# Turning the first attention's probabilities in TensorE's transpose mode instead of by a float32 matmul with the identity

## The chip, the core and the metric

The kernel runs on one core of one Trainium2 chip, as one program: one launch computes the whole function. The metric is the device time of that core in microseconds (us), the median over runs. A core has five engines that run their own instruction streams and wait for each other by semaphores: TensorE (PE in the profile; its weight loads are shown apart as PEld), VectorE (DVE), ScalarE (ACT), GpSimd (POOL) and SyncE (SP), which issues most of the transfers.

## The reference

Two blocks follow each other, on 512 latent tokens (and 256 context tokens in the first block) of 1,024 features. The first block has two layers: windowed attention with grouped keys and a sink, then a gated linear attention, each followed by a multilayer perceptron, all under modulation. The second block is a relative-position attention beside a state-space branch, then a mixture of experts. The change concerns the first layer's attention alone:

```python
def softmax_with_sink(s, sink):
    sk = sink.astype(jnp.float32)[None, :, :, None, None]
    m = jnp.maximum(jnp.max(s, axis=-1, keepdims=True), sk)
    e = jnp.exp(s - m)
    return e / (jnp.sum(e, axis=-1, keepdims=True) + jnp.exp(sk - m))

def attend_block(args):
    q, k, v, blk = args
    key_pos = blk * ATTN_BLOCK - ATTN_BLOCK + jnp.arange(n_loc)
    ok = in_window & ((key_pos >= 0) & (key_pos < L))[None, :]
    s_lat = jnp.einsum('bqhgd,bkhd->bhgqk', q, k).astype(jnp.float32)
    s_lat = jnp.where(ok, s_lat, NEG_INF)
    s_ctx = jnp.einsum('bqhgd,bkhd->bhgqk', q, k_ctx).astype(jnp.float32)
    p = softmax_with_sink(jnp.concatenate([s_lat, s_ctx], axis=-1), sink_g).astype(v.dtype)
    return (jnp.einsum('bhgqk,bkhd->bqhgd', p[..., :n_loc], v)
            + jnp.einsum('bhgqk,bkhd->bqhgd', p[..., n_loc:], v_ctx))
```

There are 16 query heads of 64 features in 4 groups, each group with one head of keys and values. A block of 128 latent queries sees the keys of its own block and of its neighbours (in a band of 128) and all 256 context keys; the 256 context queries see the context keys alone.

## The kernel before

All engines follow one fixed program, written out by hand; there is no scheduler. Weights come as a stream of tiles of 128 x 1,024 float32 from SyncE's queue into a ring of four buffers (`RAW`). A matrix product in nearly full precision is made of three matmuls on rounded parts (float32r): operands are split into a high and a low part, and `three` (L394 to L398) adds low x high, high x high and high x low in PSUM. ScalarE makes the high part (L380), VectorE the low part (L389).

The first attention is the stage from 216.4 to 588.7 us. Its work list, `heads_of_blocks`, has 96 entries, in this order: 4 groups, in each 6 blocks of 128 queries (4 latent, 2 context), in each 4 heads. An entry has `near`, the tiles of latent keys that the block sees (2, 3, 3, 2 for the latent blocks, none for the context blocks), and 2 context tiles. So a head works on 4, 5, 5, 4, 2 or 2 tiles of 128 keys. The text calls the blocks with 4 or 5 tiles long and those with 2 tiles short.

TensorE does for entry `aa`, one after the other:
- `transposes` (L726 to L735): it waits for ScalarE's exponentials of this entry and for the low parts of the entry before (`turned_low`), and turns the probabilities tile by tile, so that keys lie on the partitions. The stationary operand is the tile of `PB` (the profile calls it by the buffer it lies in, TQ), the moving operand is the identity (CONST), the output lies in `XP`.
- `keep_clock` (L444 to L447) with `STEP_FILL` = 1: one 128 x 512 matmul whose result nobody reads.
- `scores` of entry `aa + 2`: L715 to L717 on the near keys, with 64 rows, L719 and L722 add the band, then `three` (L396 to L398) on the context keys.
- `weighted_values` of entry `aa - 1`: L745, L747, L749. For the first head of a block it also waits until the outputs of the block before that are scaled (L1706).
- behind the second head of a block `out_turned` (L758) of the block before: two turns of the scaled output, by `pe.transpose`.

ScalarE takes for each entry the exponential of the next one (L1177), then copies the turned probabilities as high parts (`turned_high`, L1186) and, once a block, the turned outputs (L1192). VectorE makes the low parts (`turned_low`, L1685), the row maxima of entry `aa + 2` (L1671, L1675), scales a finished block (L1693 to L1706), splits its turned output (L1711), and in between, for three heads of four, computes one product of the modulation vector (`mod_stream`, L456), 64 in this stage. The region of `XP` that takes the turned probabilities is single: the turns of an entry wait until the low parts of the one before are made.

`pe.transpose` is used in three other places: for the block outputs (L758), in the gated linear attention (L844) and for the probabilities of the second attention (L971).

Of the kernel before, what the change touches and what calls it, by code (L numbers as in the profile page):

```python
# [22 lines left out]
P = 128  # L23
# [159 lines left out]
def backbone_kernel(nc, a, out_d):  # L183
# [3 lines left out]
    with ctx:  # L187
        sem_cache = {}

        def sem(name):  # L190
            if name not in sem_cache:
                sem_cache[name] = ctx.enter_context(nc.semaphore(name))
            return sem_cache[name]
# [26 lines left out]
        IDENT, ONES, SWAP, HALVES = (CONST[:, i * P:(i + 1) * P] for i in range(4))  # L220
# [102 lines left out]
        XPF = XP[:, :, :].rearrange("p b n -> p (b n)")  # L323
# [5 lines left out]
        PB = TQ  # L329
# [32 lines left out]
        def bank(at):  # L362
            return at.n % BANKS
# [30 lines left out]
        def three(pe, out, ah, al, bh, bl, first, last):  # L394

            pe.matmul(out, al, bh, start=first, stop=False)  # L396
            pe.matmul(out, ah, bh, start=False, stop=False)  # L397
            return pe.matmul(out, ah, bl, start=False, stop=last)  # L398
# [281 lines left out]
        def _(pe):  # L680
# [45 lines left out]
            def transposes(aa, near):  # L726

                p, n = aa % 2, len(near) + 2
                pe.wait_ge(sem("exponentials"), aa + 1)
                if aa:  # L730
                    pe.wait_ge(sem("turned_low"), aa)
                for i in range(n):
                    to = 512 + (i - len(near)) * P
                    last = pe.matmul(XPF[:, to:to + P], PB[:, p, i * P:(i + 1) * P], IDENT, start=True, stop=True)  # L734
                last.then_inc(sem("transposed"), 1)  # L735

            def weighted_values(aa, g, b, hh, near):
# [30 lines left out]
            for aa, g, b, hh, near in work:  # L768
                transposes(aa, near)
                if aa + 2 < len(work):  # L770
                    keep_clock(pe, STEP_FILL, DP[:, 2 * (aa % 2), :])
                    scores(*work[aa + 2])
                if aa:
                    weighted_values(*work[aa - 1])
                blk = aa // GROUP
                if hh == 1 and blk:
                    out_turned(blk - 1)
# [37 lines left out]
            for c, (a0, b0) in enumerate(c768):  # L815
                for k in range(KT):
                    if c == 0:
                        norm_ready("pre2", T)(pe, k)
                    last = three(pe, XP[0:64, c, 0:384], WDH[:, k // 4, (k % 4) * 64:(k % 4 + 1) * 64], WDL[:, k // 4, (k % 4) * 64:(k % 4 + 1) * 64],
                                 HH[:, k, a0:b0], HL[:, k, a0:b0], k == 0, k == KT - 1)  # L820
# [86 lines left out]
            for h in range(GLA_HEADS):  # L907
# [17 lines left out]
                for v in range(2):  # L925
                    pe.wait_ge(sem("out_squared"), 2 * h + v + 1)
                    last = pe.matmul(XP[:, 0, :], ONES, TQ[:, v, 0:LAT], start=(v == 0), stop=(v == 1))
# [113 lines left out]
            def ZT(x, k):  # L1041
                return x[:, 2 * k:2 * k + 2, LAT:T]

            for t in range(2):
                w = at.d % WRING
                tile_begin(pe, at)
                for jj in range(2):
                    group_begin(pe, at)
                    for k in range(4):
                        if t == 0 and jj == 0:  # L1050
                            pe.wait_ge(sem("z_low"), k + 1)
                        kk = (4 * jj + k) * P
                        last = three(pe, DP[:, bank(at), :].rearrange("p (a n) -> p a n", a=2), WH[:, w, kk:kk + P],
                                     WL[:, w, kk:kk + P], ZT(AH, k), ZT(AL, k), k == 0, k == 3)
# [19 lines left out]
            for m in range(4):  # L1074
                for k in range(KT):
                    if m == 0:
                        norm_ready("ffn", LAT)(pe, k)
                        pe.wait_ge(sem("router_split"), 2)
                    last = three(pe, XP[:, 0, m * 20:(m + 1) * 20], HH[:, k, m * P:(m + 1) * P], HL[:, k, m * P:(m + 1) * P],
                                 RWH[:, k * 20:(k + 1) * 20], RWL[:, k * 20:(k + 1) * 20], k == 0, k == KT - 1)  # L1080
            last.then_inc(sem("router_made"), 1)
            pe.wait_ge(sem("expert_low"), 1)
            for g in range(EXPERT_GROUPS):
                for m in range(4):
                    last = pe.transpose(XP[0:4, g, m * P:(m + 1) * P], GTS[:, m, 4 * g:4 * g + 4], IDENT)
# [1300 lines left out]
```

## Time and profile before

| | us |
|---|---|
| median of three runs | 3479.77 |
| lowest and highest | 3477.26, 3495.88 |
| profiled execution: span from the first to the last instruction | 3475.3 |
| TensorE matmul busy | 3052.2 |
| TensorE weight loads busy | 2523.9 |
| VectorE busy | 1751.9 |
| ScalarE busy | 1081.9 |
| first attention, first turn to last output turn | 372.3 |

The profile comes from one execution. It gives a span and not a time of its own; the span lies 2.0 us below the lowest and 4.5 us below the median of the three times. Busy times of one engine are sums over its instructions; those of TensorE overlap, since a matmul is drawn with its whole latency while the next one already runs. The granted clock (PEclk) is a share of 2.4 GHz: 1.00 is 2.4 GHz and 0.50 is 1.2 GHz. Over the span it is 0.891; over the first attention 0.86. In the chain of waits the pieces of a line are merged: a piece has its start, its length and how many instructions it holds.

### The profile page before, as it was taken

How to read it: one execution, taken by the hardware profiler on the slowest of the kernel's cores; microseconds unless marked ns; L12 is line 12 of the kernel's file. 1: busy time of each engine (PE TensorE's matmuls, PEld its weight loads, DVE VectorE, ACT ScalarE, POOL GpSimd, SP SyncE). 2: the span in 40 equal slices, each digit the busy share in tenths (PEclk: the TensorE clock that was granted, in tenths of full speed). 3: DMA queues.
4: the chain of work that ended last, by engine and by line, in shares of the span. 5: the costliest groups of instructions: out<-in, count | busy, mean ns of one | idle time of the engine just before them, and what ended most of it. 6: DMA issues, size and time to landing. Idle time of an engine off the chain costs nothing.

```text
span 3475.3 us, 38477 instructions
## 1 busy us (share of the span) xinstructions
PE 3052.2 (88%) x14418; PEld 2523.9 (73%) x14418; DVE 1751.9 (50%) x2824; ACT 1081.9 (31%) x1673; POOL 172.2 (5%) x151
## 2 busy tenths in 40 slices
PE   1999999879999979888987999887767697999999
PEld 0988887779999957777765888564444376888887
DVE  8456776264654654434425444423388853444433
ACT  2332333331221232322234222334343222222222
POOL 0000000000000000000000000000165300000000
PEclk6996899989999988877798999977687897999999
DMA  5111111123322310100011222111011121222222
GB/s 182 55 37 43 55 54 40 41 78 104 125 105 97 133 43 25 34 33 15 30 59 57 97 96 97 67 49 37 28 49 51 34 89 42 92 96 91 97 91 97
DMA packets 68016, 238.18 MB, mean 69 GB/s; under 512 B 7680, under 2 KB 8192, under 8 KB 67776
## 3 DMA queue, kind: packets, MB, share of 16 engines
q1 hardware_dynamic: 64224, 229.23, 19.7%
q10 hardware_dynamic: 3680, 7.42, 0.7%
q8 instruction: 74, 1.21, 0.2%
q14 instruction: 38, 0.31, 0.0%
HBM read 234.52 MB, written 2.10 MB: 68 GB/s over the span
## 4 chain that ended last, share of the span: by engine, by line
PE 79%; DVE 15%; ACT 3%; issue 2%; POOL 0%; DMA 0%; ACTq 0%; DVEq 0%
PE DP L396 20%; PE DP L398 19%; PE DP L397 19%; PE XP L734 3%; PE XP L1029 2%; DVE PR L2113 2%; PE XP L873 2%; DVE MPROD L456 2%; PE DP L447 1%; DVE TQ L2109 1%; PE XP L509 1%; DVE TQ L536 1%; DVE PR L2103 1%; DVE HL L525 1%; PE DP L893 1%
## 5 line engine op out<-in xcount | busy, mean ns | idle before, releaser
L396 PE MATMUL DP<-HH,WL 128*128 128x512 f32 (+1 forms) x1920 | 745.6, 388 | 129.8 <-DVE WL L389 84.3
L397 PE MATMUL DP<-HH,WH 128*128 128x512 f32 (+1 forms) x1920 | 717.0, 373 | 0.0
L398 PE MATMUL DP<-HL,WH 128*128 128x512 f32 (+1 forms) x1920 | 716.1, 373 | 0.0
L389 DVE TENSOR_TENSOR WL<-RAW,WH 128x1024 fp32r<-128x1024 f32 x327 | 400.5, 1225 | 391.2 <-ACT WH L380 381.4
L396 PEld LDWEIGHTS DP<-HH,WL 128*128 128x128 f32 x1920 | 371.8, 194 | 201.9 <-DVE WL L389 90.3
L396 PE MATMUL DP<-AH,WL 128*128 128x384 f32 (+1 forms) x1296 | 476.8, 368 | 18.5 <-DVE AL L2140 11.1
L380 ACT ACTIVATE WH<-RAW 128x1024 fp32r<-128x1024 f32 x327 | 343.6, 1051 | 467.0 <-PE DP L398 406.3
L398 PE MATMUL DP<-AL,WH 128*128 128x384 f32 (+1 forms) x1296 | 471.8, 364 | 0.0
L397 PE MATMUL DP<-AH,WH 128*128 128x384 f32 (+1 forms) x1296 | 471.6, 364 | 0.0
L397 PEld LDWEIGHTS DP<-HH,WH 128*128 128x128 f32 x1920 | 370.5, 193 | 58.5 <-issue 14.3
L398 PEld LDWEIGHTS DP<-HL,WH 128*128 128x128 f32 x1920 | 369.0, 192 | 47.3
L396 PEld LDWEIGHTS DP<-AH,WL 128*128 128x128 f32 x1296 | 245.2, 189 | 49.2 <-issue 17.2
L397 PEld LDWEIGHTS DP<-AH,WH 128*128 128x128 f32 x1296 | 245.3, 189 | 28.1 <-issue 1.4
L398 PEld LDWEIGHTS DP<-AL,WH 128*128 128x128 f32 x1296 | 245.0, 189 | 26.1
L456 DVE SCALAR_TENSOR_TENSOR MPROD<-RAW,COND 128x1024 f32<-128x1024 f32 x192 | 234.2, 1220 | 6.1 <-DVE MPROD L456 3.8
L509 PE MATMUL XP<-TQ,CONST 128*128 128x384 f32 (+1 forms) x240 | 105.5, 580 | 50.7 <-ACT TQ L503 50.5
L1029 PE MATMUL XP<-PR,TQ 128*128 128x512 f32 x64 | 59.1, 1078 | 76.2 <-DVE PR L2116 76.2
L734 PE MATMUL XP<-CONST,TQ 128*128 128x128 f32 x704 | 112.9, 308 | 6.2 <-DVE HL L1685 5.1
L509 PEld LDWEIGHTS XP<-TQ,CONST 128*128 128x128 f32 x240 | 46.9, 208 | 96.9 <-ACT TQ L503 59.6
L396 PE MATMUL DP<-WH,HL 128*128 128x256 f32 x304 | 94.5, 311 | 23.3 <-issue 23.3
L1177 ACT ACTIVATE TQ<-DP,ST 128x512 f32<-128x512 f32 (+2 forms) x96 | 62.5, 651 | 151.5 <-DVE ST L1675 151.4
L734 PEld LDWEIGHTS XP<-CONST,TQ 128*128 128x128 f32 x704 | 99.8, 217 | 8.0 <-issue 5.3
(319 smaller groups left out, 3899.8 us busy)
## 6 DMA issues: line engine op xcount, KB each, us to landing
RAW<-in_stream SPq DMA_DIRECT2D x423, 512.0 KB, 3.5
MATS<-in_ssm ACTq DMA_DIRECT2D x16, 256.0 KB, 2.6
X<-in_x SPq DMA_DIRECT2D x8, 384.0 KB, 6.9
BW<-in_rel ACTq DMA_DIRECT2D x4, 512.0 KB, 3.6
out<-X SPq DMA_DIRECT2D x8, 256.0 KB, 2.6
COND<-in_cond SPq DMA_DIRECT2D x1, 1024.0 KB, 5.0
CONST<-in_const SPq DMA_DIRECT2D x1, 256.0 KB, 4.9
COS<-in_rope SPq DMA_DIRECT2D x1, 256.0 KB, 11.7
```

The costliest lines, as they stand in the source:

```text
L380: act.activation(WH[:, nxt.d % WRING, :], RAW[:, nxt.u % RING, :], ACT.Copy).then_inc(hi_done, 1)
L389: dve.tensor_tensor(WL[:, w, :], RAW[:, nxt.u % RING, :], WH[:, w, :].bitcast(F32), ALU.subtract).then_inc(raw_done[nxt.u % RING], 1)
L396: pe.matmul(out, al, bh, start=first, stop=False)
L397: pe.matmul(out, ah, bh, start=False, stop=False)
L398: return pe.matmul(out, ah, bl, start=False, stop=last)
L456: dve.scalar_tensor_tensor(MPROD[:, :], RAW[:, at.u % RING, :], 1.0, COND[:, s, :], ALU.mult, ALU.mult, accum_out=MODT[:, col, s:s + 1]).t ...
L509: last = pe.matmul(XP[:, c, 0:b0 - a0], ONES, TQ[:, k % 2, a0:b0], start=(k == 0), stop=(k == tiles - 1))
L734: last = pe.matmul(XPF[:, to:to + P], PB[:, p, i * P:(i + 1) * P], IDENT, start=True, stop=True)
L873: pe.matmul(XP[:, 2 + c % 2, 0:GLA_DV], KE[rows, m, :], VT[rows, m, :], start=True, stop=True).then_inc(sem("update_made"), 1)
L1029: last = pe.matmul(XP[:, 2 + t % 2, :], CM(k), PR[:, k, :], start=(j == 0 and q == 0), stop=(j == 3 and q == 1))
L1177: act.activation(PB[:, p, 0:n], DPF[:, p * 1024 + 768 - n:p * 1024 + 768], ACT.Exp, bias=ST[:, q, 1, hh:hh + 1], accum_out=ST[:, q, 2, hh: ...
L2113: dve.tensor_tensor(PR[:, k, :], TQ[:, z, 0:LAT], q, ALU.mult).then_inc(sem("ssm_products"), 1)
```

## The change

The turns of the probabilities are issued by `pe.transpose` instead of `pe.matmul`. Operands, output, waits and signals stay the same, and so does the place of every instruction on every engine.

```diff
                 for i in range(n):
                     to = 512 + (i - len(near)) * P
-                    last = pe.matmul(XPF[:, to:to + P], PB[:, p, i * P:(i + 1) * P], IDENT, start=True, stop=True)
+                    last = pe.transpose(XPF[:, to:to + P], PB[:, p, i * P:(i + 1) * P], IDENT)
                 last.then_inc(sem("transposed"), 1)
```

## Rows read from the trace of the kernel before

**Rows 1.** The page: busy time of each engine, and the chain's shares
```profile
PE 3052.2 (88%) x14418; PEld 2523.9 (73%) x14418; DVE 1751.9 (50%) x2824; ACT 1081.9 (31%) x1673; POOL 172.2 (5%) x151
...
PE 79%; DVE 15%; ACT 3%; issue 2%; POOL 0%; DMA 0%; ACTq 0%; DVEq 0%
```

**Rows 2.** Stretches of the first attention: start:end, length, busy (instructions), PEclk, DMA share, GB/s
```profile
216.40:277.90 61.50, 61.21 (x414) 51.26 (x415) 45.47 (x91) 24.48 (x55) 0.00 (x0) 1.00 0.13 44
277.90:289.80 11.90, 10.45 (x68) 8.27 (x67) 10.94 (x31) 4.57 (x17) 0.00 (x0) 1.00 0.25 83
289.80:347.80 58.00, 58.00 (x213) 47.94 (x213) 28.87 (x66) 14.30 (x35) 0.00 (x0) 0.50 0.09 29
395.60:426.30 30.70, 30.70 (x113) 24.93 (x113) 17.77 (x43) 8.58 (x25) 0.00 (x0) 0.50 0.16 51
494.60:508.20 13.60, 13.60 (x51) 10.93 (x50) 7.84 (x17) 3.86 (x11) 0.00 (x0) 0.50 0.18 56
568.60:588.70 20.10, 15.76 (x104) 12.67 (x103) 12.39 (x41) 7.11 (x26) 0.00 (x0) 0.95 0.00 1
```

The busy times stand in the order PE, PEld, DVE, ACT, POOL.

**Rows 3.** Groups by line, 216 to 590 us: busy us, mean ns, idle before
```profile
L734 PE MATMUL XP<-CONST,TQ 128*128 128x128 f32 x704 | 112.9, 308 | 6.2 <-DVE HL L1685 5.1 <-ACT TQ L1177 1.0
```

**Rows 4.** Chain of waits at full clock, 236 to 246 us: start, us, line
```profile
238.92 0.24 PE XP L758 x2
...
243.41 1.17 PE XP L734 x10
```

**Rows 5.** Chain of waits at half clock, from 293, 310 and 329 us
```profile
297.51 0.40 PE XP L745
...
298.55 0.53 PE XP L734 x2
...
311.06 0.51 PE DP L715
...
312.40 0.51 PE DP L396
...
313.33 0.40 PE XP L745
...
315.23 0.45 PE XP L758 x2
...
336.84 2.24 PE XP L734 x10
339.08 0.43 PE DP L447
339.50 0.62 PE DP L715
...
341.38 0.51 PE DP L396
...
342.31 0.40 PE XP L745
...
344.64 0.45 PE XP L758 x2
```

**Rows 6.** The half-clock stretches, L734 alone: PE and PEld busy (instructions), PEclk
```profile
289.80:347.80 58.00, 18.60 (x74) 16.95 (x74) 0.50 0.09 29
395.60:426.30 30.70, 9.84 (x39) 8.62 (x38) 0.50 0.16 51
494.60:508.20 13.60, 4.24 (x16) 3.78 (x16) 0.50 0.18 56
```

**Rows 7.** Timeline of TensorE before two rises of the clock
```profile
344.88 2.34 PE L734 MATMUL XP<-CONST,TQ 128*128 128x128 f32 x10
...
423.85 1.92 PE L734 MATMUL XP<-CONST,TQ 128*128 128x128 f32 x8
```

**Rows 8.** Stretches of the second attention: its head work, and the next projection
```profile
2310.50:2337.00 26.50, 22.97 (x75) 12.82 (x76) 12.56 (x38) 9.87 (x27) 0.00 (x0) 0.50 0.07 23
2340.00:2348.00 8.00, 8.00 (x35) 6.13 (x33) 1.23 (x1) 2.65 (x5) 0.00 (x0) 1.00 0.26 93
```

## The prediction

> **What bounds the kernel now.** I began with the page. TensorE is busy for 88% of the span and carries 79% of the chain that ended last [rows 1], so time taken from TensorE can be time of the kernel, if it is taken where TensorE is the bound. The lines view of the first attention (216.4 to 588.7 us, 372.3 us) shows what the change touches: L734 has 704 records, 112.9 us of busy time there, and waits 6.2 us [rows 3]. The code issues 352 turns (4, 5, 5, 4, 2 and 2 turns a head in the six query blocks, 22 in all, times 4 heads, times 4 groups), so each turn is two records.
>
> Then the stretches view, cut where the granted clock changes [rows 2]. The reader should see two things. First, in the long blocks (4 or 5 turns a head) TensorE is the bound: 61.21 of 61.5 us busy at full clock, VectorE 45.47. In the short blocks (2 turns) it isn't: VectorE is busy 10.94 of 11.9 us, TensorE 10.45. Second, the clock falls to 0.50, the level of 1.2 GHz, right after each such short stretch (at 289.8, 395.6, 494.6, and again at the stage's end), and then stays down for 58.0, 30.7 and 13.6 us, though TensorE is busy for 58.00 of 58.0, 30.70 of 30.7 and 13.60 of 13.6 us. A busy TensorE is not enough here to win the clock back. What it did just before the rises at 347.8 and 426.3 is one of L734's long runs, 10 records from 344.88 and 8 from 423.85 [rows 7]; the third rise follows such a run too. The time of this stage hangs on those rises, and the change halves those runs.
>
> **What a turn costs.** By the chain of waits, ten records of L734 (five turns) take 1.17 us at full clock, 0.234 a turn [rows 4], and 2.24 us at half clock, 0.448 a turn [rows 5]. The new form stands in the same stage: L758 turns with the same operands in transpose mode, one record a turn, two in 0.24 us at full clock, 0.12 each [rows 4], and two in 0.45 us at half clock, 0.225 each [rows 5]. So a turn is halved: 0.114 us less at full clock, 0.223 less at half clock. The Trainium skill ("TensorE: Matmul & The Clock Gate", Terms) has transpose mode 4 times faster for FP32; by that a turn at half clock would be 0.112 us and the new stage worked out below 40 us shorter. The row is of this very operation, so I take the row.
>
> Nothing else changes. No instruction is moved, added or taken away on any engine; the waits before the turns and the signal behind them stay; no DMA is touched. The ScalarE copy (L1186) gets its input sooner by the time saved, and so do the VectorE subtraction (L1685) and the next turns.
>
> **The sum, if the clock stays as it is.** The half-clock stretches hold 74, 39 and 16 records [rows 6], 64.5 turns: 64.5 x 0.223 = 14.4 us, all on the path, since TensorE is never idle there. The other 575 records are 287.5 turns at full clock: at most 287.5 x 0.114 = 32.8 us. None of that comes in the short blocks, where VectorE is the bound, and in the long ones VectorE already fills 45.47 of 61.5 us [rows 2], before its waits. So the gain lies between 14 and 47 us; 30 is the middle.
>
> **The sum, if the clock is lost.** I expect this one. After the change the half-clock stretches contain all that they contain now, less half of L734, and they did not lift the clock for tens of us even with all of it. So after a fall I expect 1.2 GHz until the stage ends and the dense projections behind it start. The pieces of one head at half clock, start to start, come from three stretches of the chain [rows 5]:
> - filler matmul L447: 0.43 us, 94 times, 40.4.
> - scores against near keys, L715 to L722: 341.38 - 339.50 = 1.88 us with three near tiles (32 heads, 60.2); 312.40 - 311.06 = 1.34 us with two (32 heads, 42.9).
> - context scores, L396 to L398: 313.33 - 312.40 = 0.93 us, 96 heads, 89.3.
> - values, L745 to L749: 344.64 - 342.31 = 2.33 us with five tiles, 315.23 - 313.33 = 1.90 with four, 298.55 - 297.51 = 1.04 with two, 32 heads each: 74.6 + 60.8 + 33.3 = 168.7.
> - output turns, L758: 0.45 us, 24 times, 10.8.
> - the changed turns: 352 x 0.225 = 79.2.
>
> Together 491.5 us, less 4.5 for the scores of the first two heads, which run before the stage's first turn: 487. A short head is then 0.45 + 0.43 + 0.93 + 1.04 = 2.85 us on TensorE, still over what VectorE needs at these sizes (10.94 us for some five heads, 2.2 each), so TensorE is the bound everywhere and the pieces add up. Against 372.3 us now this is **114 us more**.
>
> For when the clock goes I have no row. At the latest it is the first short block, at 277.9, where it goes now. The long blocks ahead of it lose half of L734 as well and may drop there at once. I think this the likelier, because TensorE then has less to do in each head while VectorE's share stays, which brings a long block nearer to what the short ones are now. From the start: span 3475.3 + 114 = 3589. The profiled execution is not told apart among the three times; its span lies 4.5 us below their median of 3479.77 and I add that: **3594 us**. No other stage is touched.
>
> **Rivals.**
> 1. Half clock only from the first short block on. The first 61.5 us then stay at full clock and shrink by 0 to 72 x 0.114 = 8.2 us; at half clock they would be some 97 us by the same pieces (16 heads). That is 40 us less than the forecast: 3554 us. For it: full clock holds in these blocks now with L734 in them. Against: it is unknown how near the edge they are.
> 2. The other side, faster: the clock keeps its present pattern, because what counts is that TensorE streams, not in which mode. Then the stage is 14 to 47 us shorter: 3433 to 3465, about 3450 us. For it: L758 itself runs in step at full clock [rows 4], and rises came at 426.3 and 508.2 after only 31 and 14 us. It decides if the half-clock stretches still end within the two or three heads in which they end now. Against: the 58 us stretch with no idle time. The Trainium skill ("Perfetto Trace Analysis", Transposes) asks that a logical transpose use transpose mode and not a standard matmul, which would be this outcome. The other page ("TensorE: Matmul & The Clock Gate", Part 4) says that a transpose "doesn't count as PE-busy the same way" and that full clock doesn't engage for it; that speaks against the change and for the forecast. The trace neither proves nor denies it: the second attention, whose probabilities are turned in transpose mode (L971), sits at 0.50 in its head work and returns to 1.00 in the dense projection [rows 8], but TensorE is also idle for 3.5 of 26.5 us there.
> 3. The clock still rises sometimes, later than now: anything from 0 to 70 us more, 3480 to 3550.
> 4. The change does nothing (still two records a turn, 3480 us). L758's count speaks against it.
>
> **How the numbers follow.** Half clock nearly throughout 0.50 (3594); from the first short block 0.20 (3554); sometimes rising 0.11 (3480 to 3550); clock as now 0.16 (3450); nothing 0.03. The range must leave out no more than 0.2: it drops the faster case and the do-nothing case, and reaches from 3480, the lower end of case 3, to 3612, which is the forecast with the pieces 3 to 4% dearer than their single rows. The likeliest case alone is 3580 to 3612. Half a per cent, 17 us, is about what a measurement of this kernel can tell from no change: slower by more 0.79 (the first two and most of case 3), within 0.05, faster by more 0.16.
>
> **What would show it.** L734 with 352 records, one per turn, 0.12 us apart at full and 0.22 at half clock. The granted clock at 0.50 for over 300 us between 216 and 700 us, with TensorE busy nearly all of it, and 1.00 again soon after the projection behind the stage starts. A stage of about 487 us. ScalarE's and VectorE's waits for TensorE grow; their own durations don't. I am wrong if the clock comes back within the long blocks; then the stage is shorter than 372 us. I am half wrong if the first four blocks stay at 1.00.

## The result, and the profile after

| | before | after |
|---|---|---|
| median of four runs, us | 3479.11 | 3588.99 |
| lowest and highest | 3477.26, 3495.88 | 3587.93, 3593.37 |
| profiled execution, span | 3475.3 | 3591.6 |

The changed kernel takes 1.029 times as long, with a 95% interval of 1.025 to 1.033. The forecast was 3594 us. The profiled execution of the changed kernel took 3593.37 us, 1.8 more than its span. Two executions in the experiments' comparisons ran far longer than the rest at a lower mean clock, one of the kernel before (4972.26 us, 0.552) and one of e7 (3672.51 us, 0.785), and neither the ratios nor the median of e7 use them.

The page of the changed kernel, the busy times, the granted clock in 40 slices of 89.8 us, and the chain's shares:

```profile
PE 3176.9 (88%) x14066; PEld 2617.9 (73%) x14066; DVE 1754.3 (49%) x2824; ACT 1081.8 (30%) x1673; POOL 172.2 (5%) x151
...
PEclk6965555598999998788778999986678897999999
...
PE 80%; DVE 14%; ACT 3%; issue 2%; POOL 0%; DMA 0%; ACTq 0%; DVEq 0%; SPq 0%
```

TensorE has 352 records fewer than in [rows 1] and is busy 125 us more. The row of the clock says where: five slices in a row at 5, half of full speed. The stretches view of the changed kernel, with the columns of [rows 2]: the entry of the stage, the stage from its first turn to its last output turn, its end, and where the clock is back at 1.00:

```profile
208.00:216.40 8.40, 6.95 (x51) 6.04 (x49) 2.23 (x5) 1.45 (x4) 0.00 (x0) 0.91 0.00 0
216.50:703.40 486.90, 484.37 (x1760) 393.29 (x1760) 263.37 (x589) 129.87 (x333) 0.00 (x0) 0.50 0.11 35
...
700.00:709.90 9.90, 5.27 (x18) 4.71 (x18) 5.00 (x15) 2.27 (x3) 0.00 (x0) 0.50 0.20 64
710.00:720.00 10.00, 10.00 (x59) 10.00 (x59) 1.02 (x1) 2.78 (x4) 0.00 (x0) 1.00 0.11 40
```

The stage is 486.9 us at 1.2 GHz from its first turn to its last, against 372.3 before: 114.6 us more. The two spans differ by 116.3, so this is all of it but 2 us. TensorE is busy 484.37 of the 486.9 us; it works almost without a pause, and the clock doesn't come back until the dense projection runs. The groups of the stage:

```profile
L734 PE MATMUL XP<-CONST,TQ 128*128 128x128 f32 x352 | 96.2, 424 | 1.2 <-ACT TQ L1177 0.7 <-DVE HL L1685 0.6
...
L1177 ACT ACTIVATE TQ<-DP,ST 128x512 f32<-128x512 f32 (+2 forms) x96 | 62.4, 650 | 198.9 <-DVE ST L1675 198.9
...
L1186 ACT ACTIVATE HH<-XP 128x512 fp32r<-128x512 f32 (+2 forms) x96 | 53.8, 561 | 63.7 <-PE XP L734 63.7
```

L734 is one record a turn now (compare [rows 3]). It has half the records and still 96.2 us of busy time against 112.9, since every record is drawn at half clock. ScalarE's own work is what it was and its waits are longer: L1177 waits 198.9 us for row maxima (151.4 before), L1186 63.7 us for the turns (30.1 before). The chain of waits in a long block and in a short one:

```profile
264.60 1.09 PE XP L734 x5
265.69 0.43 PE DP L447
266.12 0.62 PE DP L715
...
267.99 0.51 PE DP L396
...
268.93 0.40 PE XP L745
...
271.25 0.87 PE XP L734 x4
...
320.50 0.45 PE XP L734 x2
...
323.36 0.45 PE XP L734 x2
```

Five turns take 1.09 us (2.24 in [rows 5]). The other pieces are those of the half-clock stretches before: the filler 0.43, near scores 267.99 - 266.12 = 1.87, context scores 0.94. A head of the short block is 323.36 - 320.50 = 2.86 us.

### The profile page after: what moved, and what is told of

Read it like the earlier page. It is cut to its first block, busy times and chain, and to the rows that moved or that the text cites. A ratio compares the mean times of both kernels' runs of the same rounds, so it can differ in the third digit from the quotient of the medians.

```text
span 3591.6 us, 37773 instructions
## 1 busy us (share of the span) xinstructions
PE 3176.9 (88%) x14066; PEld 2617.9 (73%) x14066; DVE 1754.3 (49%) x2824; ACT 1081.8 (30%) x1673; POOL 172.2 (5%) x151
## 4 chain that ended last, share of the span: by engine, by line
PE 80%; DVE 14%; ACT 3%; issue 2%; POOL 0%; DMA 0%; ACTq 0%; DVEq 0%; SPq 0%
PE DP L396 20%; PE DP L397 19%; PE DP L398 19%; PE XP L734 2%; PE DP L447 2%; PE XP L747 2%; PE XP L1029 2%; PE XP L749 2%; DVE PR L2113 2%; PE XP L873 2%; DVE TQ L2109 1%; PE XP L509 1%; DVE TQ L536 1%; DVE PR L2103 1%; DVE MPROD L456 1%
## 5 line engine op out<-in xcount | busy, mean ns | idle before, releaser
L1177 ACT ACTIVATE TQ<-DP,ST 128x512 f32<-128x512 f32 (+2 forms) x96 | 62.4, 650 | 198.9 <-DVE ST L1675 198.9
L1671 DVE TENSOR_REDUCE ST<-DP 128x1 f32<-128x512 f32 (+2 forms) x96 | 61.9, 645 | 96.8 <-PE DP L398 96.5
L447 PE MATMUL DP<-HH 128*128 128x512 f32 x158 | 106.8, 714 | 0.0
```

Source lines behind the costliest of these rows:

```text
L447: pe.matmul(out, HH[:, KT - 1, 0:P], HH[:, KT - 1, P:P + 512], start=True, stop=True)
```

## The experiments

Each ratio is the time of a variant over that of the kernel before, run beside it, with its 95% interval. Two theories stood at the outset for why a stage with less work lost the clock. **Mode**: transpose mode doesn't count for the clock. **Amount**: what counts is the work on the array, whatever the mode. A third question was where the clock is lost and where it is won back.

### e1: one record a turn without transpose mode

```diff
-        PB = TQ
+        PB = HH[:, 2:4, 0:5 * P]
...
-                    last = pe.transpose(XPF[:, to:to + P], PB[:, p, i * P:(i + 1) * P], IDENT)
+                    last = pe.matmul(XPF[:, to:to + P], PB[:, p, i * P:(i + 1) * P], IDF[:, :], start=True, stop=True)
```

> The changed kernel, with the turns made by an ordinary matmul on float32r operands (probabilities rounded to float32r when they are written, identity in float32r): 352 records like the changed kernel, but no transpose mode. The low parts of the probabilities come out as zeros. Theory 'mode' (transpose mode itself doesn't keep or lift the clock): these ordinary matmuls do count, so the clock rises again in the long blocks as before and the stage is under 430 us, the whole near 3480. Theory 'amount' (the float32 turns held the array for two records of full-rate work, any single record is too little): half clock through the stage, about 487 us, the whole near 3589, as with the change. I expect amount.

Measured: 3595.7 us in two runs, ratio 1.031 (1.022 to 1.039). Nearly the whole stage, which goes from 216.0 to 708.0 us:

```profile
217.40:703.00 485.60, 485.02 (x1742) 395.27 (x1741) 261.22 (x581) 127.90 (x329) 0.00 (x0) 0.50 0.11 35
```

The clock falls at 217.4, 1.4 us after the first turn starts, and doesn't come back in the stage, as with the change, and without one changed turn in transpose mode. Transpose mode isn't needed to lose the clock.

### e2: each turn twice, in transpose mode

```diff
-                    last = pe.transpose(XPF[:, to:to + P], PB[:, p, i * P:(i + 1) * P], IDENT)
+                    for _ in range(2):
+                        last = pe.transpose(XPF[:, to:to + P], PB[:, p, i * P:(i + 1) * P], IDENT)
```

> Every turn is issued twice in transpose mode: 704 records again, with the same weight loads as before the change. If the number of records and TensorE's busy time decide, the clock behaves as before and the time is 3480 us. If the float32 matmul's own work decides (mode or amount), the clock stays at 0.50 through the stage, and it costs 352 x 0.225 = 79 us more than the change: stage 566 us, the whole 3668. I expect the second.

Measured: 3463.9 us, ratio 0.994 (0.991 to 0.997). My expectation was wrong by 204 us. The line's records (it is L735 here) and four stretches, in the columns of [rows 2]:

```profile
L735 PE MATMUL XP<-CONST,TQ x704: 272/273/476, 216.8 to 584.8; 128*128 128x128 f32 x176
```
```profile
215.30:259.60 44.30, 43.61 (x162) 36.06 (x162) 18.80 (x38) 11.09 (x25) 0.00 (x0) 0.50 0.04 13
259.60:310.80 51.20, 48.60 (x330) 40.12 (x330) 41.26 (x94) 19.73 (x53) 0.00 (x0) 1.00 0.19 62
310.80:324.50 13.70, 13.69 (x50) 11.09 (x50) 8.14 (x20) 3.86 (x11) 0.00 (x0) 0.50 0.17 48
324.50:396.20 71.70, 69.69 (x475) 57.88 (x474) 57.55 (x129) 27.66 (x70) 0.00 (x0) 1.00 0.17 56
```

With 704 transpose-mode records the clock falls and rises as it did with 704 float32 records. So the mode theory falls, and a part of my amount theory with it: I had taken a float32 record for twice the work of a transpose-mode record. For the clock, one record of the one is worth about one of the other. The change took away half of them, and that is all it had to do. What in a record counts isn't shown: TensorE is busy 43.61 of 44.3 us ahead of the rise at 259.6 here and 484.37 of 486.9 us in the changed kernel without a rise, so its busy share doesn't tell the two apart. In this profile the clock had fallen at 215.3, before the first turn, and the long blocks of the first group won it back at 259.6; the changed kernel fell at 214.9 and never did.

### e3 and e4: transpose mode in one kind of block only

```diff
+                    if near:
+                        last = pe.matmul(XPF[:, to:to + P], PB[:, p, i * P:(i + 1) * P], IDENT, start=True, stop=True)
+                    else:
+                        last = pe.transpose(XPF[:, to:to + P], PB[:, p, i * P:(i + 1) * P], IDENT)
```

> Transpose mode only in the blocks with 2 turns a head (64 turns), the float32 matmul in the long ones. Theory: the long blocks' runs of float32 turns are what lifts the clock. So it falls in each short block as before or a little sooner, and rises again in the long ones: 3470 to 3495 us, with three or four rises in the stage. The rival (any loss of float32 turns after a fall locks the clock) gives over 3560.

> The reverse: transpose mode only in the blocks with 4 or 5 turns a head (288 turns), float32 matmuls in the short ones. Theory: no rise in the long blocks, half clock from the first fall to the end of the stage. Against the change only the 64 short turns are dearer, 64 x 0.223 = 14 us: 3603 us, or up to 40 us less if the first four blocks hold full clock. The rival (the short blocks decide) gives about 3480.

Measured: in the short blocks only, 3491.6 us, ratio 1.000 (0.997 to 1.004), in the expected range and with three rises. In the long blocks only (the two arms exchanged), 3593.4 us, ratio 1.029 (1.021 to 1.036), with runs at 3579 and at 3607. Of the first two half-clock stretches of the one, and of the other's stage:

```profile
281.40:346.30 64.90, 64.90 (x238) 52.90 (x237) 35.40 (x82) 17.06 (x46) 0.00 (x0) 0.50 0.10 33
390.60:438.40 47.80, 47.14 (x169) 38.27 (x170) 26.99 (x65) 12.58 (x34) 0.00 (x0) 0.50 0.14 45
```
```profile
218.60:711.00 492.40, 492.40 (x1798) 403.01 (x1798) 260.89 (x580) 128.96 (x326) 0.00 (x0) 0.50 0.10 35
```

The stage of the second, from its first turn to its last output turn, is 501.0 us, 14 more than with the change: the dearer short turns. The runs at 3579 are 28 us below those at 3607; a fall that comes later than at the entry would fit, but only a run at 3607 was profiled. It is the long blocks' turns that win the clock back. Taking transpose mode into the short blocks alone gains nothing that the runs show. VectorE is the bound there at full clock, and what the cheaper turns save at half clock stands against half-clock stretches that are longer in this profile: 64.9, 47.8 and 30.8 us against 58.0, 30.7 and 13.6. The two aren't told apart.

### e5: a burst of dense work at the start of each group

```diff
-                    keep_clock(pe, STEP_FILL, DP[:, 2 * (aa % 2), :])
+                    keep_clock(pe, 17 if aa % 24 == 0 else STEP_FILL, DP[:, 2 * (aa % 2), :])
```

> The changed kernel with 16 extra filler matmuls (L447) after the turns of the first head of each group, 64 in all. At half clock they take 0.43 us each, so each burst holds TensorE on dense work for about 7 us and should lift the clock to 1.00, four times. The question is whether the long blocks with transpose-mode turns hold full clock once they have it. If they hold it until the next short block: half clock about 130 to 180 us, stage near 375 us, the whole 3470 to 3490 us. If they don't: the clock falls again within a few heads of each burst, and the fillers only cost 64 x 0.24 to 0.43: 3600 to 3615 us. I lean to holding for part of the time, 3500.

Measured: 3450.0 us, ratio 0.989 (0.986 to 0.992), 50 us under what I leaned to. A burst that starts at half clock (timeline of TensorE), and the stretches:

```profile
304.35 5.58 PE L447 MATMUL DP<-HH 128*128 128x512 f32 x17
```
```profile
222.10:276.70 54.60, 53.85 (x348) 43.43 (x346) 44.03 (x90) 21.85 (x52) 0.00 (x0) 1.00 0.15 49
276.70:307.50 30.80, 30.80 (x108) 24.09 (x107) 21.61 (x56) 9.38 (x31) 0.00 (x0) 0.50 0.20 66
307.50:362.10 54.60, 53.84 (x346) 43.52 (x344) 44.34 (x93) 21.75 (x53) 0.00 (x0) 1.00 0.14 45
```

Each burst lifts the clock, and the long blocks with one transpose-mode record a turn then hold 1.00 for 54.6 us, until the first short head. They keep the clock; what they can't do is win it back.

### e6, e7 and e8: filler where TensorE's work is thin

```diff
-                    keep_clock(pe, STEP_FILL, DP[:, 2 * (aa % 2), :])
+                    keep_clock(pe, (4, 0, 3, 2)[len(near)], DP[:, 2 * (aa % 2), :])
```

> The changed kernel with filler matmuls after the turns of each head by the block's kind: 4 for heads with 2 turns, 3 with 4 turns, 2 with 5 turns (1 each before). If what locked the clock was the lost amount of work on the array and not transpose mode, the clock stays at 1.00 almost throughout (half clock under 100 us), the extra fillers cost 0.24 us each beside a VectorE that is the bound in the short blocks: stage about 325 to 345 us, the whole 3430 to 3450, faster than both. If transpose mode itself keeps the clock down: half clock throughout, 192 extra fillers at 0.43, stage about 570, the whole over 3670.

> The kernel before the change (float32 turns) with 3 fillers instead of 1 in the short blocks only, where VectorE is the bound and the clock falls. If the short blocks are where the clock is lost, the three stretches at half clock go: some 40 us less, 3440 us. If the fillers come at their full price and the clock falls all the same: 32 heads x 2 x 0.24 = 15 us more, 3495.

> The changed kernel with two fillers a head instead of one, everywhere. A dose between: if amount decides, this lies near the edge, and the clock may or may not come back: anything from 3480 to 3625 (half clock throughout with 94 x 0.43 = 40 us more). I expect half clock for more than 200 us of the stage, because the short blocks stay thin, and a time above 3490.

The second is the kernel before with `STEP_FILL if near else 3`, the third the changed kernel with 2. Measured: 3425.8 us, ratio 0.986 (0.979 to 0.994), with three runs at 3424 to 3427 and one at 3457; 3438.1 us, ratio 0.987 (0.984 to 0.991), with six runs at 3437 to 3439 and three at 3454 to 3457; 3484.8 us, ratio 0.999 (0.994 to 1.003), with runs from 3455 to 3501. Most of the stages of the first two:

```profile
216.40:533.20 316.80, 312.93 (x1930) 244.72 (x1929) 257.00 (x581) 122.57 (x330) 0.00 (x0) 1.00 0.17 54
```
```profile
216.40:540.00 323.60, 321.17 (x2121) 264.09 (x2121) 254.99 (x568) 124.85 (x322) 0.00 (x0) 1.00 0.16 53
```

Both profiles keep 1.00 until the last few us of the stage. From first turn to last output turn the first takes 322.6 us (214.4 to 537.0) and the second 334.9 (215.0 to 549.9). The time of the first is 4 us under the range that I gave, that of the second within 2 us of its number. Matmuls that nobody reads, in the changed kernel, turn 486.9 us into 322.6. Of the second stretch of the third kernel, with a uniform 2 (half clock again, 85.3 us without a pause):

```profile
299.10:384.40 85.30, 85.30 (x298) 66.59 (x298) 43.51 (x95) 21.57 (x53) 0.00 (x0) 0.50 0.11 38
```

With two fillers a head the clock is won back, but late: its mean over the 389 us of this stage is 0.75, which is half clock for about half of it, some 195 us. I had expected more than 200 us of half clock and a time above 3490; the median is 5 us under that.

### e9, e10 and e11: filler at the entry

```diff
             scores(*work[1])
+            keep_clock(pe, 6, XP[:, 3, :])
             for aa, g, b, hh, near in work:
```

> The changed kernel with 6 filler matmuls between the scores of the first two heads and the first turns, where TensorE waits about 1 us for the first exponentials, and nothing else. In the changed kernel's profile the clock fell there, at 214.9 us, before the first changed instruction; after the bursts of e5 it held 1.00 through the long blocks with the same turns. Theory: the long blocks hold a clock that they have and cannot win back one that is lost. So the first four blocks run at 1.00, the clock falls in the first short block and stays at 0.50 to the end of the stage: 3553 to 3562 us (the rival of the prediction that was priced at 3554). Rival: the long blocks don't hold it, and the time is as with the change, 3589.

> e6 (4, 3 or 2 fillers for heads with 2, 4 or 5 turns) with the same 6 fillers at the entry. One of e6's four runs took 3457 us at a lower mean clock than the others' 3424 to 3427; if that was a fall at the entry, all runs are now within 3424 to 3430.

> The changed kernel with the 6 fillers at the entry, 4 fillers a head in the short blocks and one, as before, in the long ones. If the long blocks hold full clock with transpose-mode turns and one filler (as after e5's bursts), the stage has no half clock and saves the 96 extra fillers of e6 in the long blocks, up to 96 x 0.24 = 23 us of TensorE, of which VectorE's bound leaves perhaps half: 3408 to 3420 us. If one fall happens in a long block it isn't won back before the next short block: 3440 to 3480 and a wide spread.

Measured for the entry alone: 3551.3 us (3550.2 to 3553.1), ratio 1.017 (1.011 to 1.022), 2 us under the range that I gave. Its stretches, around the entry, in the long blocks, and for most of what follows:

```profile
205.00:216.60 11.60, 10.67 (x80) 9.70 (x80) 3.72 (x9) 2.15 (x6) 0.00 (x0) 1.00 0.00 0
216.60:272.00 55.40, 54.65 (x347) 44.13 (x345) 46.11 (x94) 23.86 (x58) 0.00 (x0) 0.98 0.15 49
...
283.00:660.00 377.00, 376.42 (x1369) 305.54 (x1369) 206.38 (x466) 101.41 (x264) 0.00 (x0) 0.50 0.11 37
```

The fall comes at 269.2 (timeline of TensorE; the first line is the last head of the fourth long block, and the first turns of a short block start at 271.02):

```profile
267.92 0.63 PE L734 MATMUL XP<-CONST,TQ 128*128 128x128 f32 x4 [0.75 <-DVE HL L1686]
...
269.25 0.48 PE L745 MATMUL XP<-VHL,HH 128*128 128x128 f32 x1
```

TensorE has waited 0.75 us for VectorE's low parts ahead of these turns, and has then computed the thin scores of a short head, two heads ahead. So the changed kernel loses 38 us of its 110 by a fall at the entry (39 by the stage, 447.5 us here) and the rest from the end of the first long blocks on. In its own profile the entry looks like this (timeline of TensorE):

```profile
213.28 0.38 PE L715 MATMUL DP<-KDH,AL 64*128 64x256 f32 x1 [0.93 <-DVE VHL L1659]
...
216.54 1.11 PE L734 MATMUL XP<-CONST,TQ 128*128 128x128 f32 x4 [0.66 <-ACT TQ L1177]
```

TensorE waits 0.93 us for the values' low parts, computes two thin score products, and waits 0.66 us for the first exponentials; the clock fell between the two. All of this comes before the first changed instruction. The profiles of e2 and e5 fell at the same place. Those of e1, e4 and e8 fell a little later, at 217.4, 218.6 and 217.2: the second wait had been 1.02 or 1.03 us, and the first head's four turns, one record each, had been issued. The three profiles with eight records in the first head that got through that wait at full clock (the kernel before, e3, e7) didn't fall, and neither did e6, with three fillers behind its four records; two, in e8, weren't enough. So the waits are one part of this fall, and the thinner turns behind them may be another. The six fillers of e9 start at 215.27 in its profile, in the second wait. That is ahead of the turns and behind the point where the changed kernel fell, 214.9, so why none of the four runs of e9 has the longer time of such a fall isn't shown.

Entry and fillers together: 3428.2 us (3424.8 to 3430.1), ratio 0.981 (0.976 to 0.987). Its four runs lie together, as expected; that e6's one run at 3457 had been a fall at the entry is likely but not shown. With fillers in the short blocks only, six runs lay at 3418, 3423, 3425, 3471, 3472 and 3526 us, median 3447.7, at mean granted clocks from 0.900 down to 0.868; the spread goes with the clock, so all six are given. That is above the 3408 to 3420 hoped for, and near the 3440 to 3480 with a wide spread that I had named for a fall in a long block. Its fastest run, profiled, still fell three times ahead of the stage's end, right before or in short blocks, for 10.2, 6.8 and 3.4 us, and four fillers a head in the short block won the clock back:

```profile
268.10:278.30 10.20, 10.20 (x37) 8.01 (x35) 5.74 (x16) 2.32 (x7) 0.00 (x0) 0.50 0.23 78
278.30:350.00 71.70, 70.48 (x447) 56.22 (x445) 62.85 (x140) 29.31 (x78) 0.00 (x0) 1.00 0.18 60
```

The best kernel that I would keep is the changed one with 4, 3 or 2 fillers and 6 at the entry: 3428 us with 5 us between its runs.

## Why the prediction was right

**The bound and the price of a turn.** A turn was to go from two records to one, 0.225 us at half clock. Measured 1.09 us for five, 0.218 (and in e10, at full clock, 0.57 us for five, against 1.17 before). The factor of 4 for FP32 in the Trainium skill ("TensorE: Matmul & The Clock Gate", Terms) isn't there; it is 2.24 to 1.09, about 2.

**The sum at half clock.** 487 us worked out, 486.9 measured from the first turn to the last output turn. The pieces hold one by one (near scores 1.87 against 1.88, a short head 2.86 against 2.85). That they could simply be added rests on TensorE being the bound everywhere at half clock, and it was busy 484.37 of 486.9 us. The median came 5 us under the forecast's 3594. About half of that is the 4.5 us that I added between span and time, where the four executions have 1.8 to 1.9; the rest is that the other three executions are 4 to 6 us shorter than the profiled one, whose span of 3591.6 us is 2 us over the 3589 worked out.

**Where the clock goes.** I had chosen between "at once" (3594) and "in the first short block" (3554). Both prices were right: e9 is the second, 3551. But the reason that I gave for the first isn't what the profiles show, so that "at once" came true is in part luck. I wrote that the long blocks, with half of L734 gone, come nearer to what the short ones are. They hold full clock well enough once they have it: 54.6 us after each burst, and 52 us in e9. In the profile of the changed kernel the clock falls at the entry, between two waits that were there before the change, and with six fillers in the second wait all four runs of e9 took the lower time. Nothing in the prediction looks at that entry. That all four runs of the changed kernel lie at 3588 to 3593, and none near 3551, makes it likely that it falls around there in every one of them. Whether the thinner turns have a share in that isn't shown: the profiled run fell ahead of them, and e1, e4 and e8 fell just behind them. The price of the second case also rested on a place that was read wrongly: I wrote that the clock goes "now" in the first short block, at 277.9, but before the change it goes behind that block, at 289.8 [rows 2], and in e9 one head ahead of it, at 269.2. The price held all the same, within 3 us.

**Why it doesn't come back.** The reasoning from [rows 2] and [rows 7] stood: TensorE, busy without a pause, stayed at 0.50 for 58 us, and each rise followed a long run of L734. e3 and e4 show that it is those runs in the long blocks that matter. The rival "clock as now" failed, and e2 shows what it lacked: the same turns, issued twice, bring the clock back.

**The rules weighed against rows.** The Trainium skill, "TensorE: Matmul & The Clock Gate", Part 4, says that a transpose doesn't count as busy in the same way. It gave the right sign for the wrong reason: e1 loses the clock without transpose mode, and e2 keeps the old pattern with transpose mode alone. The Trainium skill's "Perfetto Trace Analysis", Transposes, asks for transpose mode instead of a standard matmul; here that by itself cost 110 us. It costs nothing once the clock is cared for: with fillers, the changed turns are in the fastest kernels (3426 us against 3438 with float32 turns, though their fillers differ too, so the 12 us are not the mode's alone).

## What to carry to other kernels

Before taking work off TensorE, look at what its clock did after its last falls. If it stayed at half speed for tens of us while TensorE was busy without a pause, as here for 58 us, the stage lives near an edge, and work taken away there can cost several times what it saves; here up to 47 us hoped for became 110 lost. Holding the clock and winning it back are two different needs, so look for the thin places where it falls, an entry with two short waits included, and put cheap filler there, in a wait or where another engine is the bound anyway; then take the work away.

## What I had not expected of the hardware

- A transpose-mode record of 128 x 128 float32 did about as much for the clock as a record of the float32 matmul: 3464 us with 704 of the one, 3485 with 704 of the other on the same chip. I can't explain why the first is even a little faster (0.994, 0.991 to 0.997).
- With one record a turn the stage stayed at half clock for 486.9 us, TensorE busy for 484.37 of them, while its long blocks, once at full clock, stayed there for 54.6 us at a time, until a short head (e5). What the clock was before decides what the same work gets.
- Why the clock falls between the waits at the entry in some profiles (the changed kernel, e2, e5) and not in others, with the same instructions ahead of it, stays open.
- The kernel before isn't steady either: over the comparisons its runs, but for the one named with the result, lay between 3458 and 3515 us, at mean granted clocks from 0.897 in the fastest to 0.880 in the slowest. Of the kernels whose profile keeps the clock through nearly all of the stage, e10 varies by 5 us, e7 by 21 (its nine runs without the one named there) and e6 by 33.
